# Seven small loads of the opening issued by ScalarE instead of SyncE

## The chip, the cores and the metric

The kernel runs on one core of a Trainium2 chip. The core has TensorE (PE), VectorE (DVE), ScalarE (ACT), GpSimd (POOL) and SyncE (SP); each runs its own list of instructions in order, and they wait for one another on semaphores. DMAs between DRAM and the on-chip memory are issued by an engine's instruction and then run by 16 DMA engines, which all issuers share. SP's DMAs go to the queue that the profile calls q1, ACT's to q10, POOL's to q0. The metric is the device time of one execution in microseconds (us), and lower is better.

## The reference

Two layers of a causal decoder on 256 tokens of width 1024 in float32. What matters here is its start: six modulation vectors come from `silu(c) @ mod_w`, the first layer's input is normalised and modulated, and then meets one wide input projection.

```python
mod = jnp.einsum('bd,lde->lbe', jax.nn.silu(c), mod_w) + mod_b[:, None, :]
for l in range(DEPTH):
    sh_m, sc_m, gt_m, sh_f, sc_f, gt_f = jnp.split(mod[l], 6, axis=-1)
    h = modulate(rms_norm(x, norm_w[l, 0]), sh_m, sc_m)
    if l % 2 == 0:
        y = hgrn2_ssd_mixer(h, ...)   # starts with proj = h @ w_in, 1024 x 6672
    else:
        y = rwkv7_mixer(h, ...)
    x = x + gt_m[:, None, :] * y
    h = modulate(rms_norm(x, norm_w[l, 1]), sh_f, sc_f)
    x = x + gt_f[:, None, :] * grouped_moe(h, router_w, router_b, w1, w3, w2)
return rms_norm(x, final_norm_w)
```

The seven small inputs of this case are `ev_dt_bias` and `ev_a_log` (16 numbers each), `ev_d_skip` (16 numbers, spread to 128 partitions in two loads), the last 16 columns of `ev_w_in` (called `w_dt`, 1024 x 16), `router_w` (1024 x 16) and `router_b` (16 numbers, repeated to 128 partitions). They are first used long after the opening: ACT waits for them at the step that computes `a_neg`, which the trace has at 221 us.

## The kernel before, in words

Weights come in tiles of 128 partitions x 4096 floats (2 MB; each tile is 1024 rows of 2 KB). They land in a ring of six slots, in a fixed order. For the first layer it is mod 0, 1, 2, 3, then in 2, mod 4, in 3, mod 5, in 0, mod 6, in 1, mod 7, in 4, and so on, where "mod j" is 512 columns of `mod_w` and "in j" is 512 columns of `ev_w_in`. I number them T0 (mod 0), T1, T2, T3 (mod 3), T4 (in 2), T5 (mod 4), T6 (in 3), T7 (mod 5), T8 (in 0), T9 (mod 6), T10 (in 1), T11 (mod 7), T12 (in 4). The first six fill the six slots. From T6 on, SP waits (`wait_used`) until the tile that held the slot has been used: T6 waits for mod 0, T7 for mod 1, T8 for mod 2, T9 for mod 3, T10 for in 2. T2 waits for the small vectors that ACT loads at the very start. All tile loads of this part are issued on SP at L537.

SP's list is: the six first tiles, then `load_small()` with its seven DMAs (L541 to L549), then T6 and the rest.

The work around it: ACT issues x and seventeen vectors (L1667, L1673), then computes squares and copies of x (L1691, L1692) and the root of the norm (L1701, L1704), which is `norm_root(0)`. Then `mod_evac(0, bank[6])` waits until PE has multiplied mod 0 to 3 (PE L895) and copies the row out (ACT L1683); PE turns it into columns (L882), DVE makes the modulation gain and scales (L2111), ACT adds the shift (L1712, `norm_shift(0)`), and PE begins the projection with in 2 (PE L862), then in 3, in 0 and in 1 (64 matmul instructions of 128x256 in the records for each tile).

Of the kernel before, what the change touches and what calls it, by code (L numbers as in the profile page):

```python
# [32 lines left out]
P = 128  # L33
D = 1024
S = 256
KB = D // P
# [4 lines left out]
HEAD = 64  # L41
NH = D // HEAD
# [4 lines left out]
IN_COLS = 4 * D + D + XBC + NH  # L47
NE = 16
# [4 lines left out]
SLOTS = 6  # L53
# [53 lines left out]
def trunk(nc, t, out):  # L107
# [30 lines left out]
    with ExitStack() as ctx:  # L138
        def sb(name, shape, dt=F32):
            return ctx.enter_context(nc.sbuf_tensor(name, shape, dt))  # L140

        def sem(name):
            return ctx.enter_context(nc.semaphore(name))
# [12 lines left out]
        def buf(i, n=1):  # L156
            return arena[:, i * BUF:(i + n) * BUF]
# [63 lines left out]
        dt_bias = sb("dt_bias", [NH, 1])  # L221
        a_log = sb("a_log", [NH, 1])
        a_neg = sb("a_neg", [NH, 1])
        dskip = sb("dskip", [P, KB])
        w_dt = buf(9)[:, 8 * P:9 * P].rearrange("p (k n) -> p k n", k=KB)
        router_w = sb("router_w", [P, KB, 2 * NE])
        strip_sum = sb("strip_sum", [P, NE])
        router_b = sb("router_b", [P, NE])
# [7 lines left out]
        small_landed = sem("small_landed")  # L236
# [27 lines left out]
        row_block = lambda ap: ap.rearrange("(k p) n -> p k n", p=P)  # L264
# [226 lines left out]
        def total_of(k):  # L491

            return k + 1 + (k + 1) // 2
# [20 lines left out]
        def _(sp):  # L514
# [21 lines left out]
                for dst, src in srcs:  # L536
                    sp.dma_start(dst, src).then_inc(tile_landed[slot], 16)  # L537

            def load_small():

                sp.dma_start(dt_bias[:], t["ev_dt_bias"].rearrange("a h -> h a")).then_inc(small_landed, 16)  # L541
                sp.dma_start(a_log[:], t["ev_a_log"].rearrange("a h -> h a")).then_inc(small_landed, 16)
                skip = t["ev_d_skip"].rearrange("a (j two) -> two (a j)", two=2)
                for hh in range(2):
                    sp.dma_start(dskip[hh * HEAD:(hh + 1) * HEAD, :],
                                  skip[hh:hh + 1, :].to_broadcast([HEAD, KB])).then_inc(small_landed, 16)
                sp.dma_start(w_dt, row_block(t["ev_w_in"][0])[:, :, IN_COLS - NH:IN_COLS]).then_inc(small_landed, 16)
                sp.dma_start(router_w[:, :, NE:2 * NE], row_block(t["router_w"])).then_inc(small_landed, 16)
                sp.dma_start(router_b[:], t["router_b"].rearrange("(a e) -> a e", a=1).to_broadcast([P, NE])  # L549
                              ).then_inc(small_landed, 16)  # L550

            def wait_used(l, n):

                kind, l_mod, j = plan[l][n][0]
# [28 lines left out]
            def last_unit(l, slot):  # L583
                return max(u for u in range(UNITS) if units[l][u][0] == slot)

            for l in range((NSUB + 1) // 2):
                base = M[l]
                for n, (tile, slot, _) in enumerate(plan[l]):
                    if n >= SLOTS:

                        if tile[0] == "wo":
                            continue
                        wait_used(l, n - SLOTS)
                    elif l == 0 and n == 2:

                        sp.wait_ge(vec_landed, 16 * (len(VEC) - COND))
                    elif l > 0:
                        wait_unit(l - 1, last_unit(l - 1, slot))
                    load(tile, slot)
                    if l == 0 and n == SLOTS - 1:  # L600
                        load_small()
                n_stage = len(plan[l])
                if NSUB < 2 * l + 2:
                    break

                names = ("moe_w1", "moe_w3", "moe_w2")

                def half_load(u, e):

                    pair, kind, h = u // 6, u % 6 // 2, u % 2  # L610
                    rows = 2 if kind == 2 else 4
                    slot = units[l][u][0]
                    src = t[names[kind]][l, 2 * pair + e].rearrange("(p k) n -> p k n", p=P)[:, rows * h:rows * (h + 1), :]
                    dst = weight_half(slot, e).rearrange("p (k n) -> p k n", k=rows)
                    sp.dma_start(dst, src).then_inc(tile_landed[slot], 16)  # L615

                def first_load(slot, halves=(0, 1)):

                    for e in halves:
                        half_load(ORDER[l].index(slot), e)  # L620

                last = [max(n for n in range(n_stage) if n % SLOTS == slot) for slot in range(SLOTS)]
                first_out = places[l, "wo" if l else "out"][0]
                order = sorted(range(SLOTS), key=lambda slot: last[slot])
                for i, slot in enumerate([x for x in order if last[x] < first_out]):

                    wait_used(l, last[slot])
                    if l:

                        sp.wait_ge(ry_full, 5 + i)  # L630
                        if i == 2:
                            sp.wait_ge(u_ready, 16)
                            for n in places[1, "wo"]:
                                load(plan[1][n][0], plan[1][n][1])
                    first_load(slot)
                if l:
                    sp.wait_ge(og_ready, 2)
                else:
                    sp.wait_ge(ob_ready, 1)
                    sp.wait_ge(basics, 3)  # L640
                    for rows in y_dram:
                        sp.dma_start(rows.rearrange("(p r) (c s) -> p (r c) s", r=4, s=S),
                                     zeros.unsqueeze(1).to_broadcast([P, 16, S])).then_inc(base["zeroed"], 16)
                for slot in range(SLOTS, 9):
                    first_load(slot)
                first_load(10, (0,) if l else (0, 1))
                if l:
                    first_load(9, (1,))
                for slot in [x for x in order if last[x] >= first_out]:
                    wait_used(l, last[slot])  # L650
                    first_load(slot)
                if l:
                    first_load(10, (1,))
                else:
                    first_load(9, (1,))
                if not l:
                    sp.wait_ge(base["zeroed"], 16 * LAYERS)
                first_load(9, (0,))

                sp.wait_ge(base["tab_ready"], l + 1)  # L660
                for u in range(POOL_SLOTS, UNITS):
                    wait_unit(l, u - POOL_SLOTS)
                    for e in range(2):
                        half_load(u, e)
# [991 lines left out]
        def _(act):  # L1656
# [24 lines left out]
            def mod_evac(g, row_bank):  # L1681
                act.wait_ge(mod_full, MOD_GROUPS[g][1])
                act.activation(mod_rows[g], row_bank[:], ACT.Copy).then_inc(mod_row, 1)  # L1683
            def norm_root(k, meanwhile=None, dst=norm_rstd):

                act.preload_act_table_set("natural_log_exp_and_others")
                for u in range(4):
                    if k == 0:
                        act.wait_ge(xT_psum, u + 1)
                        flat = lambda x: x[:, 2 * u:2 * u + 2, :].rearrange("p k s -> p (k s)")  # L1690
                        act.activation(flat(squares), bank[u][:], ACT.Square).then_inc(sq_ready, 1)  # L1691
                        act.activation(flat(xT), bank[u][:], ACT.Copy).then_inc(xT_evac, 1)  # L1692
                    else:
                        act.wait_ge(x_ready, 4 * (k - 1) + u + 1)
                        act.activation(squares[:, 2 * u:2 * u + 2, :], xT[:, 2 * u:2 * u + 2, :],
                                       ACT.Square).then_inc(sq_ready, 1)
                if meanwhile:
                    meanwhile()
                act.wait_ge(total_full, total_of(k))
                total = bank[3][:, 0:NT] if meanwhile else norm_total(k)  # L1700
                act.activation(dst, total, ACT.Ln, bias=eps_col[:, 0:1],  # L1701
                               scale=1.0 / (D * (32 if meanwhile else 1))).then_inc(root_ready, 1)
                act.wait_ge(root_ready, 2 * k + 1)
                act.activation(dst, dst, ACT.Exp, scale=-0.5).then_inc(root_ready, 1)  # L1704
# [25 lines left out]
            def pairs_of(i):  # L1730
                return [buf(i)[:, 2 * u * S:(2 * u + 2) * S] for u in range(4)]

            norm_root(0)
            mod_evac(0, bank[6])
            norm_shift(0)
            act.wait_ge(vec_cols, 3)
# [16 lines left out]
            for u in range(4):  # L1753
                n = evac[0]
# [135 lines left out]
            if NSUB >= 3:  # L1890
# [5 lines left out]
                for u in range(4):  # L1896
                    for dst, bias in ((sgT, "od_w_dec0"), (aT, "od_a0")):
                        n = evac[0]
# [831 lines left out]
```

## Time and profile before

| | |
|---|---|
| runs shown | 1120.8, 1120.91, 1117.95 us; median 1120.8 |
| profiled execution, its own time | 1119.43 us |
| its span in the trace | 1117.7 us |
| PE busy | 1025.7 us (92%) |
| DVE, ACT, POOL busy | 420.4, 274.4, 128.0 us |
| mean granted TensorE clock | 0.966 |

The profile is of one execution. "Busy" is the time in which an engine ran instructions; DMA-issuing instructions are listed apart (SPq, ACTq) and not counted as busy. The chain of waits goes back from the last instruction to whatever released each step. A row of the time line gives start, duration, engine, line, operation, output<-input, shape, count, and in brackets the idle time before it and what ended it. For DMA issues the duration is the time that the issuing engine was held, not the transfer; "us to landing" runs from the issue's start to the last byte.

### The profile page before, as it was taken

The numbers are of one execution on the slowest core, as the hardware profiler recorded it, in microseconds if no ns is written. First come the engines' busy times: TensorE is split into PE (matmuls) and PEld (weight loads), VectorE is DVE, ScalarE is ACT, GpSimd is POOL, SyncE is SP. The second block draws the span as 40 slices with busy tenths as digits, with TensorE's granted clock in tenths as the row PEclk, the third lists the DMA queues.
The fourth block names the chain that finished last, engine by engine and source line by source line (L and its number), as shares of the span: only waits on it lengthen the run. The fifth ranks groups of instructions, "written<-read, shape, count | busy, mean of one in ns | idle before, by whom it ended". The sixth has DMA issues, their size and how long they took to land.

```text
span 1117.7 us, 14796 instructions
## 1 busy us (share of the span) xinstructions
PE 1025.7 (92%) x5922; PEld 642.4 (57%) x5922; DVE 420.4 (38%) x930; ACT 274.4 (25%) x495; POOL 128.0 (11%) x164
## 2 busy tenths in 40 slices
PE   4799999999999989999997899999989799997866
PEld 3586688888368743333332688658868433332224
DVE  0334756757641232111211577954351412111013
ACT  2211111153321212211220554243230212211012
POOL 6002131120000021000100204010000200110000
PEclk9899899999989989999999999999989899999999
DMA  9797675626995999999999922000359799999991
GB/s 346 257 387 287 217 261 179 222 85 247 389 407 191 420 400 420 420 420 421 421 418 373 338 76 76 1 2 2 120 225 421 293 418 422 420 421 420 422 410 59
DMA packets 94235, 327.81 MB, mean 293 GB/s; under 512 B 12747, under 2 KB 18311, under 8 KB 69597
## 3 DMA queue, kind: packets, MB, share of 16 engines
q1 hardware_dynamic: 86720, 311.59, 70.9%
q0 software_dynamic: 6112, 12.01, 2.9%
q10 hardware_dynamic: 1340, 3.32, 0.8%
q8 instruction: 47, 0.77, 0.3%
q14 instruction: 16, 0.12, 0.0%
HBM read 320.71 MB, written 15.26 MB: 301 GB/s over the span
## 4 chain that ended last, share of the span: by engine, by line
PE 70%; SPq 13%; DMA 10%; DVE 4%; ACT 1%; issue 1%; ACTq 1%; DVEq 0%
PE bank L862 18%; PE bank L1241 12%; SPq L615 10%; DMA ring<-in_moe_w 8%; PE bank L932 8%; PE bank L1271 6%; PE bank L873 5%; PE bank L1003 2%; PE bank L895 1%; PE bank L1187 1%; PE bank L1538 1%; SPq L537 1%; PE bank L1106 1%; PE bank L1528 1%; PE bank L1446 1%
## 5 line engine op out<-in xcount | busy, mean ns | idle before, releaser
L862 PE MATMUL bank<-arena,ring 128*128 128x256 f32 x960 | 214.6, 385 | 5.9 <-DMA ring<-in_ev_w_in 2.8
L862 PEld LDWEIGHTS bank<-arena,ring 128*128 128x128 f32 x960 | 184.4, 193 | 32.8 <-issue 3.9
L1241 PE MATMUL bank<-ring,arena 128*64 128x512 f32 x640 | 143.3, 599 | 12.2 <-DMA ring<-in_moe_w 12.2
L2472 DVE TENSOR_TENSOR arena<-scratch,bank 128x256 f32<-128x256 f32 x34 | 18.1, 608 | 243.7 <-PE bank L1241 243.7
L1241 PE MATMUL bank<-arena 128*64 128x512 f32 x448 | 100.0, 594 | 7.9 <-DMA arena<-in_moe_w 7.9
L1241 PEld LDWEIGHTS bank<-ring,arena 128*64 128x64 f32 x640 | 46.4, 138 | 105.8 <-issue 96.0
L932 PE MATMUL bank<-arena,ring 128*128 128x256 f32 x384 | 88.0, 392 | 2.9 <-DVE arena L2701 2.9
L932 PEld LDWEIGHTS bank<-arena,ring 128*128 128x128 f32 x384 | 75.3, 197 | 14.4 <-issue 3.6
L1241 PEld LDWEIGHTS bank<-arena 128*64 128x64 f32 x448 | 31.5, 137 | 73.2 <-issue 59.4
L1271 PE MATMUL bank<-ring,arena 128*64 128x512 f32 x256 | 60.9, 625 | 10.3 <-DMA ring<-in_moe_w 7.9
L1271 PE MATMUL bank<-arena 128*64 128x512 f32 x288 | 64.4, 596 | 0.6 <-issue 0.4
L2087 DVE SCALAR_TENSOR_TENSOR arena<-ring,csilu,arena 128x512 f32<-128x512 f32 x77 | 57.9, 752 | 2.7
L873 PE MATMUL bank<-ring,arena 128*128 128x512 f32 x128 | 57.2, 607 | 0.0
L1878 ACT ACTIVATE arena<-bank 128x256 f32<-128x256 f32 x34 | 13.4, 395 | 139.0 <-PE bank L1259 139.0
L2489 DVE TENSOR_SCALAR arena<-bank,here 128x512 f32<-128x512 f32 x17 | 12.8, 751 | 91.4 <-PE bank L1271 91.4
L1271 PEld LDWEIGHTS bank<-ring,arena 128*64 128x64 f32 x256 | 19.5, 142 | 47.1 <-issue 43.6
L749 POOL DMA_INDIRECT arena<-token_rows,moved x17 | 17.5, 1027 | 244.6 <-DVE moved L2480 240.2
L873 PEld LDWEIGHTS bank<-ring,arena 128*128 128x128 f32 x128 | 24.9, 196 | 30.3 <-issue 30.2
L1271 PEld LDWEIGHTS bank<-arena 128*64 128x64 f32 x288 | 20.0, 137 | 37.3 <-issue 35.0
L1745 ACT ACTIVATE arena<-bank 128x512 f32<-128x512 f32 x28 | 16.2, 598 | 100.7 <-PE bank L873 54.4
L1874 ACT ACTIVATE scratch<-bank 128x512 f32<-128x512 f32 x17 | 10.2, 597 | 123.5 <-PE bank L1241 123.5
L2128 DVE SCALAR_TENSOR_TENSOR arena<-bank,modT,arena 128x256 f32<-128x256 f32 x32 | 13.6, 478 | 57.9 <-PE bank L932 52.0
(397 smaller groups left out, 1311.0 us busy)
## 6 DMA issues: line engine op xcount, KB each, us to landing
ring<-in_moe_w SPq DMA_DIRECT2D x106, 1024.0 KB, 24.6
arena<-in_moe_w SPq DMA_DIRECT2D x86, 1024.0 KB, 23.7
ring<-in_mod_w SPq DMA_DIRECT2D x24, 2048.0 KB, 13.2
ring<-in_ev_w_in SPq DMA_DIRECT2D x13, 2048.0 KB, 13.0
ring<-in_od_w_rkv SPq DMA_DIRECT2D x6, 2048.0 KB, 14.7
ring<-in_ev_w_out SPq DMA_DIRECT2D x4, 2048.0 KB, 20.7
expert_rows<-arena SPq DMA_DIRECT2D x2, 2048.0 KB, 11.3
arena<-expert_rows POOLq DMA_DIRECT2D x2, 2048.0 KB, 17.3
```

What stands on the lines that cost most here:

```text
L615: sp.dma_start(dst, src).then_inc(tile_landed[slot], 16)
L749: pool.indirect_dma_start(landing, None, rows_dram, bass.IndirectOffsetOnAxis(ap=moved[:, 0:1], axis=0), bounds_check=S - 1, oob_is_err=Fa ...
L862: mm = pe.matmul(ps[:, c * S:(c + 1) * S], w_cols(slot)[:, k, (2 * half + c) * P:(2 * half + c + 1) * P], src[:, k, :], start=(k == 0), st ...
L873: mm = pe.matmul(ps[:, :], src[:, k, tt * P:(tt + 1) * P], w_cols(slot)[:, k, :], start=(k == 0), stop=(k == KB - 1))
L932: mm = pe.matmul(bank[d // 2][:, (d % 2) * S:(d % 2 + 1) * S], w_rows(slot)[:, kk, d * P:(d + 1) * P], srcs(4 * j + kk), start=(j == 0 and ...
L1003: mm = pe.matmul(ps[:, hh * 64:(hh + 1) * 64], et, right, start=True, stop=True)
L1241: mm = pe.matmul(bank[4 + half][e * C:(e + 1) * C, :], hgT[:, kb, e * C:(e + 1) * C], piece(slot, e, kb), start=(kb == 0), stop=(kb == KB ...
L1271: mm = pe.matmul(bank[6 + half][e * C:(e + 1) * C, :], hidT[:, f, e * C:(e + 1) * C], weight_half(slot, e)[:, v:v + W], start=(f == 0), st ...
L1745: act.activation(dst, bank[n % 4][:], func, **kw).then_inc(proj_evac, 1)
L2087: ins = stt(acc, w_cols(slot)[:, k, :], csilu[:, k:k + 1], acc, ALU.mult, ALU.add)
L2128: ins = stt(xT[:, b, :], bank[b // 2][:, (b % 2) * S:(b % 2 + 1) * S], gt, xT[:, b, :], ALU.mult, ALU.add)
L2472: tt_(hid.rearrange("s (f p) -> s p f", f=FB)[:, :, fs], hsil.rearrange("s (p f) -> s p f", f=FB)[:, :, fs], bank[5][:].rearrange("s (p f) ...
```

## The change

The function `load_small` moves from SP's program to ACT's, with `act.dma_start` in place of `sp.dma_start`; the seven DMAs, their sources, destinations and semaphore are the same. It is called right after `norm_root(0)` and ahead of `mod_evac(0, bank[6])`.

```diff
@@ SP @@
-            def load_small():
-                sp.dma_start(dt_bias[:], t["ev_dt_bias"].rearrange("a h -> h a")).then_inc(small_landed, 16)
...
                     load(tile, slot)
-                    if l == 0 and n == SLOTS - 1:
-                        load_small()
@@ ACT @@
+            def load_small():
+
+                act.dma_start(dt_bias[:], t["ev_dt_bias"].rearrange("a h -> h a")).then_inc(small_landed, 16)
+                act.dma_start(a_log[:], t["ev_a_log"].rearrange("a h -> h a")).then_inc(small_landed, 16)
+                skip = t["ev_d_skip"].rearrange("a (j two) -> two (a j)", two=2)
+                for hh in range(2):
+                    act.dma_start(dskip[hh * HEAD:(hh + 1) * HEAD, :],
+                                   skip[hh:hh + 1, :].to_broadcast([HEAD, KB])).then_inc(small_landed, 16)
+                act.dma_start(w_dt, row_block(t["ev_w_in"][0])[:, :, IN_COLS - NH:IN_COLS]).then_inc(small_landed, 16)
+                act.dma_start(router_w[:, :, NE:2 * NE], row_block(t["router_w"])).then_inc(small_landed, 16)
+                act.dma_start(router_b[:], t["router_b"].rearrange("(a e) -> a e", a=1).to_broadcast([P, NE])
+                              ).then_inc(small_landed, 16)
+
             norm_root(0)
+            load_small()
             mod_evac(0, bank[6])
             norm_shift(0)
```

SP's list before, from its first tile; `ring` is the weight ring, `arena<-in_ev_w_in 128x8x16` is the load of `w_dt`:

```order
L537 DMA ring<-in_mod_w 128x8x512 x4
L537 DMA ring<-in_ev_w_in 128x8x512
L537 DMA ring<-in_mod_w 128x8x512
L541 DMA dt_bias<-in_ev_dt_bias 16x1
L542 DMA a_log<-in_ev_a_log 16x1
L545 DMA dskip<-in_ev_d_skip 64x8x1 x2
L547 DMA arena<-in_ev_w_in 128x8x16
L548 DMA router_w<-in_router_w 128x8x16
L549 DMA router_b<-in_router_b 128x16
L537 DMA ring<-in_ev_w_in 128x8x512
```

SP's list now, at the same place:

```order
L537 DMA ring<-in_mod_w 128x8x512 x4
L537 DMA ring<-in_ev_w_in 128x8x512
L537 DMA ring<-in_mod_w 128x8x512
L537 DMA ring<-in_ev_w_in 128x8x512
L537 DMA ring<-in_mod_w 128x8x512
L537 DMA ring<-in_ev_w_in 128x8x512
```

T5 (the second row of `in_mod_w`) is now followed directly by T6 (in 3).

ACT's list before, from the root of the norm; the row with `modT` is the shift that PE's projection waits for:

```order
L1701 ACTIVATE scratch<-bank,eps_col 128x256
L1704 ACTIVATE scratch<-scratch 128x256
L1683 ACTIVATE arena<-bank 128x512
L1712 ACTIVATE arena<-arena,modT 128x256 x8
L1737 ACTIVATE lb_all<-lb_all 128x24
```

ACT's list now (the file is shorter by fifteen lines ahead of this place, so L1686, L1689, L1668, L1697 and L1736 are the old L1701, L1704, L1683, L1712 and L1737):

```order
L1686 ACTIVATE scratch<-bank,eps_col 128x256
L1689 ACTIVATE scratch<-scratch 128x256
L1720 DMA dt_bias<-in_ev_dt_bias 16x1
L1721 DMA a_log<-in_ev_a_log 16x1
L1724 DMA dskip<-in_ev_d_skip 64x8x1 x2
L1726 DMA arena<-in_ev_w_in 128x8x16
L1727 DMA router_w<-in_router_w 128x8x16
L1728 DMA router_b<-in_router_b 128x16
L1668 ACTIVATE arena<-bank 128x512
L1697 ACTIVATE arena<-arena,modT 128x256 x8
L1736 ACTIVATE lb_all<-lb_all 128x24
```

All seven DMAs now stand between the root of the norm and the copy of the modulation row.

## Rows read from the trace of the kernel before

**Rows 1.** First part of the page: busy time of PE.

```profile
PE   1025.7 (92%) x5922; PEld 642.4 (57%) x5922; DVE 420.4 (38%) x930; ACT 274.4 (25%) x495; POOL 128.0 (11%) x164
```

**Rows 2.** Chain of waits (start, duration, what), opening, and one later tile.

```profile
...
25.45 5.24 SPq L541
...
34.70 2.56 SPq L547
...
37.30 3.81 SPq L548
...
41.16 5.26 SPq L549
...
46.46 8.62 DMA ring<-in_ev_w_in
...
164.86 13.87 PE bank L862 x64
```

**Rows 3.** Time line of PE, 25 to 60 us.

```profile
29.11 1.92 PE L895 MATMUL bank<-ring,arena 128*32 128x512 f32 x16 [3.29 <-DMA ring<-in_mod_w]
...
35.52 16.84 PE L862 MATMUL bank<-arena,ring 128*128 128x256 f32 x64 [2.70 <-ACT arena L1712]
55.12 5.24 PE L862 MATMUL bank<-arena,ring 128*128 128x256 f32 x16 [2.76 <-DMA ring<-in_ev_w_in]
```

**Rows 4.** Groups of PE by line and form, 55.1 to 98.4 us.

```profile
L862 PE MATMUL bank<-arena,ring 128*128 128x256 f32 x192 | 43.2, 389 | 2.8 <-DMA ring<-in_ev_w_in 2.8
```

**Rows 5.** Time line of ACT, 20 to 46 us.

```profile
21.08 0.42 ACT L1704 ACTIVATE scratch<-scratch 128x256 f32<-128x256 f32 x1
31.10 0.60 ACT L1683 ACTIVATE arena<-bank 128x512 f32<-128x512 f32 x1 [9.61 <-PE bank L895]
34.47 3.30 ACT L1712 ACTIVATE arena<-arena,modT 128x256 f32<-128x256 f32 x8 [2.77 <-DVE arena L2111]
```

**Rows 6.** Stretches: length, busy us of engines, PEclk, DMA share, GB/s.

```profile
30.00:32.00 2.00, 1.28 (x15) 0.38 (x7) 0.00 (x0) 0.60 (x1) 0.00 (x0) 1.00 1.05 387
...
40.00:42.00 2.00, 2.00 (x8) 1.66 (x7) 1.24 (x2) 0.00 (x0) 0.00 (x0) 0.71 0.09 6
...
54.00:56.00 2.00, 0.88 (x2) 0.79 (x3) 0.00 (x0) 0.00 (x0) 0.00 (x0) 0.70 1.05 390
56.00:58.00 2.00, 2.00 (x6) 1.56 (x6) 0.00 (x0) 0.00 (x0) 0.00 (x0) 0.50 1.06 389
```

**Rows 7.** Time lines of ACT's issues (first, last of 18) and of SP.

```profile
1.36 0.45 ACTq L1667 DMA_DIRECT2D arena<-in_x  x1
...
8.02 0.32 ACTq L1673 DMA_DIRECT2D arena<-in_od_ln_b  x1
...
47.56 4.45 SPq L537 DMA_DIRECT2D ring<-in_ev_w_in  x1
```

**Rows 8.** What SP's queue waited for: total us, times, longest.

```profile
SPq L537 <- DMA arena<-in_od_ln_b: 13.3, 1, 13.3
```

**Rows 9.** DMA queues: packets, MB, share; 2 to 5.4 us.

```profile
q1 hardware_dynamic: 501, 1.03, 85.3%
```

**Rows 10.** The same, 5.9 to 9.9 us.

```profile
q10 hardware_dynamic: 286, 1.01, 63.7%
q1 hardware_dynamic: 296, 0.61, 39.5%
```

**Rows 11.** The same, 38 to 49 us: the seven small loads.

```profile
DMA packets 3586, 0.61 MB, mean 55 GB/s; under 512 B 3360, under 2 KB 3360, under 8 KB 3586
...
q1 hardware_dynamic: 3586, 0.61, 34.7%
```

**Rows 12.** The same, 39 to 43 us.

```profile
DMA packets 768, 0.06 MB, mean 15 GB/s; under 512 B 748, under 2 KB 748, under 8 KB 768
```

**Rows 13.** The same, 47.6 to 52.01 us.

```profile
DMA packets 703, 1.29 MB, mean 292 GB/s; under 512 B 76, under 2 KB 76, under 8 KB 703
```

**Rows 14.** DMA issues and their us to landing: T3, issued at 15.64 us.

```profile
ring<-in_mod_w SPq DMA_DIRECT2D x1, 2048.0 KB, 13.4
```

**Rows 15.** The same: T4, issued at 16.27 us.

```profile
ring<-in_ev_w_in SPq DMA_DIRECT2D x1, 2048.0 KB, 19.0
```

More of the change, by code:

```diff
@@ L537, in load @@
                     sp.dma_start(dst, src).then_inc(tile_landed[slot], 16)
-            def load_small():
-                sp.dma_start(dt_bias[:], t["ev_dt_bias"].rearrange("a h -> h a")).then_inc(small_landed, 16)
[L542 to L550, printed above, removed]
             def wait_used(l, n):
```

## The prediction

> **What bounds the kernel now.** I read the page first: PE is busy 92% of the span [rows 1], so time is won only where PE stands still or runs at the lower clock. Then the chain of waits of the opening: from 25.45 us it runs along SP's issues of the small loads and ends with the load of T6 (in 3), issued at 46.46 and landed 8.62 us later [rows 2]. That looks like 21.0 us (46.46 less 25.45) to be had. The time line of PE shows what these 21.0 us cost: PE worked on in 2 from 35.52 to 52.36 beside them and then stood 2.76 us until T6 had landed at 55.1 [rows 3]. [...] The next three tiles took 43.2 us [rows 4], where a tile at full clock takes 13.87 [rows 2], so 41.6 for three: 1.6 us lost. The stretch from 40 to 42 us, where DMA moved 6 GB/s [rows 6], tells why T6 was late.
>
> The other chain that starts PE runs through ACT: its first wait is 9.61 us long and ends at 31.10, when PE has the product of mod 3; ACT's copy, a PE step, DVE's scaling and ACT's shift follow, and PE starts in 2 at 35.52 [rows 3, 5]: 4.42 us from that copy's start to PE's. This chain has no slack.
>
> **What is removed.** With SP's seven issues gone, T6 follows T5 at 25.4. Its slot was freed by mod 0, which PE has used by then. T5 and T6 need 5.4 us each at the 387 GB/s of [rows 6] (2.1 MB), and the q1 stream no longer stops, so T6 lands near 46 plus whatever the small packets take, well ahead of the end of in 2 (52.4 or later). T7 to T9 stand behind it, and their slots are free by then. T10 waits for the end of in 2 and has two tiles of PE work (28 us) to land. So the pause and its clock go: 2.76 + 1.6 = 4.4 us, as long as in 2 starts at 35.52. Put otherwise, the old kernel behaves as one whose projection starts at 35.52 + 4.4 = 39.9 and never pauses. The change wins or loses by where its start lies against 39.9.
>
> **What is added: the same packets, on another queue.** From 38 to 49 us 3360 packets under 512 B ran [rows 11]: the small loads are 16 + 16 + 512 + 512 + 1024 + 1024 + 128 = 3232 elements or short rows, 202 for each of 16 DMA engines, plus a completion for each load. They were busy 34.7% of 11 us, 3.8 us; less 226 large packets at 85 ns (2048 B at 387/16 GB/s), 1.2 us over 16 engines, that leaves 2.6 us, or 12.5 ns a packet. So beside the stream they cost it at most 2.6 us in all. T3 landed at 15.64 + 13.4 = 29.0 and T4 at 16.27 + 19.0 = 35.3 [rows 14, 15]. How q10 and q1 share is in [rows 10]: 286 packets against 296, one for one. A pair of a large and a small packet is 85 + 12.5 = 98 ns. A queue that joins is served late: x was issued at 1.36 [rows 7], and until 5.4 only q1 had packets [rows 9]. Taking about 3.3 us from the first issue at 21.55 (ACT's root ends at 21.50 [rows 5]; the ends are 1 and 4 us), q10 is served from 24.9. By 29 some 40 small packets per engine have passed, 0.5 us; by 35 just over 100, 1.4 us. The first delays mod 3 and through it the start of in 2 to 36.0; the second makes T4 land at 36.7, and that is the later one.
>
> **What is added: ACT's time.** Seven issues stand in the 9.61 us wait. ACT's 18 issues at the start took 0.28 to 0.6 us each ([rows 7] for the first and last); seven of them would be 3 us and hidden. But those were short queues. On SP, dt_bias, 0.1 KB, held the engine 5.24 us, and router_b 5.26 [rows 2]: an issue ends only when the one before it has been written out, and a queue takes only so many packets. How many: T8's issue ended at 52.01 [rows 7]; ahead of it lay T6 and T7, 130 per engine with completions, and from 47.6 to 52.01 some 627 large packets had gone [rows 13], 39 per engine. That leaves 91. Take 94 for the limit (the same count at dt_bias gives that). On q10 the packets per engine are 1 + 1 + 32 + 32 + 64, with completions 135 up to w_dt, and 200 up to router_w. So router_w's issue ends when 135 - 94 = 41 have drained, router_b's when 200 - 94 = 106 have. At 98 ns a packet, because q1 is now always full, 106 take 10.4 us: ACT is free at 24.9 + 10.4 = 35.3, not 31.1, and the copy of the modulation row waits behind router_b's issue. PE starts in 2 4.42 us later, at 39.7. Against 39.9 that is a gain of 0.2 us.
>
> Both ends for this unmeasured stall: nothing, if the issues stay at 0.4 us; then T4's landing at 36.7 decides, and the change gains 3.2 us. Or the 21.0 us that the same issues took on SP [rows 2], so ACT free at 42.5, in 2 at 46.9 and a loss of 7.0 us. I take 35.3, which lies between, because both the limit and the one-for-one sharing are counted in rows near this place.
>
> **The sum.** -4.4 + 4.2 = -0.2 us, against the profiled execution's own 1119.43: 1119.2. That execution lies 1.4 us under the median of the runs shown (1120.8), so a median of about 1120.5. Everything later in the program waits on this start through PE, so the sign and size carry through.
>
> **Rivals.**
> A, the forecast: the stall eats the gain; net -2.4 to +2 as q10 is first served between 22.7 and 27.
>
> B, ACT doesn't stall: the small packets drain quicker than one per large packet, or the limit is higher. For it: ACT's 18 issues ran at 0.3 us although SP had given T0 and T1 (130 per engine) by 1.9 us (15.23, when T2 goes, less 13.3 [rows 8]). Against it: those 18 never put 94 on q10. [...] Price: -3.2, so 1116.2 on the profiled execution's basis and 1117.6 as a median. [...]
>
> C, slower: the 4-byte elements of dskip block the DMA engine. From 39 to 43 us 748 short packets went [rows 12], 47 per engine, 85 ns each, though only 12.5 were busy. If that time can't be overlapped with q1, the first 66 cost 170 ns a pair and the next 40 some 115: 15.8 us, ACT free at 40.7, in 2 at 45.1, and a loss of 5.2 us: 1124.6, as a median 1126.0. It decides as soon as ACT is free later than 39 us or T4 lands later than 43. For it: router_b's long issue with the queue nearly alone. Against it: the low busy share, which leaves room for the other queue.
>
> D, the queues share one writer of descriptors, and each of ACT's issues waits behind a tile of SP's: seven times 5.3 us, ACT free at 58.6, a loss of 23 us: 1142. Against it the issues of [rows 7], beside a q1 that held two tiles.
>
> [...]
>
> **How the numbers follow.** A 0.53, B 0.20, C 0.19, D 0.04, something else 0.04. 0.3% is 3.4 us and about what a measurement of this kernel can tell from no change. B lies on that bound: half of it counts as faster, with the low edge of A and part of the rest 0.17. C and D, with the upper edge of A, are slower: 0.25. The rest is 0.58. The range goes from B's median less 1.5 (1116) to C's plus 0.6 (1126.6); A alone is 1118 to 1122.7.
>
> **What would show it.** After the root of the norm ACT's issues of dt_bias to w_dt are short, router_w's ends near 29 and router_b's near 35; the copy of the row starts there; PE starts in 2 at 39 to 40, and in 3 follows without a pause at full clock. In B that copy starts before 32. In C ACT is free only after 39. I am wrong in the whole frame if PE pauses ahead of in 3 again, or if the start moves and the end doesn't.

## The result and the profile after

| | kernel before | changed kernel |
|---|---|---|
| median | 1117.95 us (7 runs) | 1126.2 us (7 runs) |
| ratio of times | | 1.0058, 95% interval 1.0032 to 1.0084 |
| profiled execution, its own time | 1119.43 us | 1126.2 us |
| span | 1117.7 us | 1124.4 us |

The change makes the kernel 0.3 to 0.8% slower. (The ratio is not the quotient of the two medians; that is 1.0074 and lies in the interval too.) I had forecast no change, with a median of about 1120.5 us; the time lies in the stated range, at the place that rival C named (a median of 1126.0), but the case I held likeliest failed.

The chain of waits of the opening, after (start, duration, what). It answers to [rows 2]:

```profile
21.93 0.65 ACTq L1724
...
22.61 0.64 ACTq L1726
...
23.29 8.98 ACTq L1727
...
32.30 8.25 ACTq L1728
...
40.59 0.61 ACT arena L1668
...
41.24 1.91 PE bank L867 x8
```

(Line numbers are those of the changed kernel: L880 is the old L895, L867 the old L882, L847 the old L862.) The chain no longer runs through SP. It runs through ACT, which is held 8.98 us by router_w's issue and 8.25 us by router_b's, and begins the copy of the modulation row (L1668) only then. The time line of PE after, against [rows 3]:

```profile
31.61 3.64 PE L880 MATMUL bank<-ring,arena 128*32 128x512 f32 x16 [6.24 <-DMA ring<-in_mod_w]
41.24 1.89 PE L867 MATMUL bank<-strip_sum,arena 128*128 128x16 f32 x8 [6.00 <-ACT arena L1668]
45.83 29.52 PE L847 MATMUL bank<-arena,ring 128*128 128x256 f32 x126 [2.70 <-ACT arena L1697]
```

PE starts in 2 at 45.83 in place of 35.52. The pause ahead of in 3 is gone, as forecast. The pieces of the chain that hold all four tiles (in 2, in 3, in 0, in 1) and what follows:

```profile
45.83 57.58 PE bank L847 x256
103.41 13.73 PE bank L858 x32
```

The four tiles take 57.58 us. Before, they took from 35.52 to 98.35, 62.8 us, so 5.25 are won there; 10.31 are lost ahead of them, and at the end of in 1 the changed kernel is 5.06 us late. From there to the first expert tile both run alike: the chain reaches it at 402.66 us against 397.47, 5.19 late.

Where the 10.31 come from is in the DMA queues. From 24 to 37 us, after (packets, MB, share):

```profile
q1 hardware_dynamic: 1286, 2.60, 62.5%
q10 hardware_dynamic: 1090, 0.00, 4.1%
```

and from 37 to 40 us:

```profile
q1 hardware_dynamic: 531, 1.06, 92.5%
q10 hardware_dynamic: 530, 0.03, 11.9%
```

In the second stretch 33 pairs (one packet of each queue) per engine passed in 3 us, about 90 ns each, much as counted from [rows 10] and [rows 11]. In the first, 13 us passed only 68 small packets per engine, and q1 moved 2.60 MB where 387 GB/s [rows 6] would have moved 5.0. The first stretch holds the dskip packets. The stretches show it too (PEclk, DMA share and GB/s end each row); in [rows 6] the stream ran at 387 GB/s from 30 to 32 us:

```profile
28.00:30.00 2.00, 0.00 (x0) 0.00 (x0) 0.00 (x0) 0.00 (x0) 0.00 (x0) 0.90 0.58 171
...
34.00:36.00 2.00, 1.25 (x8) 0.00 (x0) 0.00 (x0) 0.00 (x0) 0.00 (x0) 0.50 0.54 148
```

### The profile page after: what moved, and what is told of

Same layout as the page of the kernel before. It is cut to its first block, busy times and chain, and to the rows that moved or that the text cites. A ratio compares the mean times of both kernels' runs of the same rounds, so it can differ in the third digit from the quotient of the medians.

```text
span 1124.4 us, 14796 instructions
## 1 busy us (share of the span) xinstructions
PE 1025.8 (91%) x5922; PEld 640.0 (57%) x5922; DVE 419.8 (37%) x930; ACT 274.4 (24%) x495; POOL 127.9 (11%) x164
## 4 chain that ended last, share of the span: by engine, by line
PE 71%; SPq 11%; DMA 9%; DVE 4%; ACTq 2%; ACT 1%; issue 1%; DVEq 0%
PE bank L847 19%; PE bank L1226 11%; SPq L600 11%; PE bank L917 8%; DMA ring<-in_moe_w 6%; PE bank L1256 6%; PE bank L858 5%; DMA arena<-in_moe_w 3%; PE bank L988 2%; PE bank L880 1%; PE bank L1172 1%; PE bank L1523 1%; PE bank L817 1%; PE bank L1091 1%; ACTq L1727 1%
## 5 line engine op out<-in xcount | busy, mean ns | idle before, releaser
L847 PE MATMUL bank<-arena,ring 128*128 128x256 f32 x960 | 212.2, 383 | 3.1 <-ACT arena L1697 2.7
L847 PEld LDWEIGHTS bank<-arena,ring 128*128 128x128 f32 x960 | 182.9, 192 | 29.1 <-issue 3.9
L1256 PE MATMUL bank<-ring,arena 128*64 128x512 f32 x256 | 61.6, 631 | 10.5 <-DMA ring<-in_moe_w 8.1
## 6 DMA issues: line engine op xcount, KB each, us to landing
ring<-in_ev_w_in SPq DMA_DIRECT2D x13, 2048.0 KB, 10.5
```

Of the source, the lines that this page charges most:

```text
L847: mm = pe.matmul(ps[:, c * S:(c + 1) * S], w_cols(slot)[:, k, (2 * half + c) * P:(2 * half + c + 1) * P], src[:, k, :], start=(k == 0), st ...
L1256: mm = pe.matmul(bank[6 + half][e * C:(e + 1) * C, :], hidT[:, f, e * C:(e + 1) * C], weight_half(slot, e)[:, v:v + W], start=(f == 0), st ...
```

## The experiments

In all of them "copy" is ACT's copy of the modulation row, and "start" is PE's start of in 2. The kernel before has 31.10 and 35.52, the changed one 40.59 and 45.83. The openings of single executions differ by about 1 us (the root of the norm ends between 20.3 and 22.0), and PE's clock in them differs too: the kernel before and the two versions below whose small loads come late on SP have the same opening, but from 28 to 30 us PE was granted 1.00, 0.93 and 0.64 of its clock, and their starts are 35.52, 36.82 and 36.90.

**dskip as rows.** The source of the 4-byte packets taken away.

```diff
-                    act.dma_start(dskip[hh * HEAD:(hh + 1) * HEAD, :],
-                                   skip[hh:hh + 1, :].to_broadcast([HEAD, KB])).then_inc(small_landed, 16)
+                    act.dma_start(skip_row[hh * HEAD:(hh + 1) * HEAD, :],
+                                   t["ev_d_skip"].to_broadcast([HEAD, NH])).then_inc(small_landed, 16)
...
+            for hh in range(2):
+                act.activation(dskip[hh * HEAD:(hh + 1) * HEAD, :], skip_row[hh * HEAD:(hh + 1) * HEAD, hh:NH:2], ACT.Copy)
```

> The changed kernel, but each half of dskip is loaded as whole rows of 16 floats (64 packets of 64 B in place of 512 of 4 B), and ACT picks the even or odd columns beside the exponential of a_log. Theory E (4-byte packets hold the DMA engines): q1 no longer falls to 165 GB/s between 26 and 37 us. Up to router_w there are 1+1+4+4+64+64 packets per engine with 6 completions, 144, and router_b's issue ends when 144-94=50 have drained: at 98 ns a pair from 24.3, near 29, inside ACT's wait. ACT's copy of the modulation row starts at 31 to 32, PE starts in 2 at 36 to 37 with no pause ahead of in 3; against the kernel before -2 to -4 us in the first 100 us. Theory N (the number of packets alone, each pair costing 185 ns as seen in the changed kernel whatever the size): 50 pairs take 9.3 us, ACT free near 34, PE starts near 39, -1 us.

Measured: median 1117.7 us against 1120.78 for the kernel before beside it, ratio 0.9971 (0.9952 to 0.999). The time line of ACT:

```profile
23.18 6.82 ACTq L1728 DMA_DIRECT2D router_b<-in_router_b  x1
33.26 0.60 ACT L1669 ACTIVATE arena<-bank 128x512 f32<-128x512 f32 x1 [12.97 <-PE bank L881]
```

ACT is free at 30.0, inside its wait, as E has it and N hasn't. The start, 38.50, is about 2 us later than expected: the copy waits for PE, whose product of mod 3 came after a wait of 4.73 us at half the clock (PEclk 0.50 from 30 to 34 us, 1.00 in the kernel before):

```profile
29.55 3.64 PE L881 MATMUL bank<-ring,arena 128*32 128x512 f32 x16 [4.73 <-DMA ring<-in_mod_w]
```

3.64 us against 1.92 in [rows 3]. One thing did not fit E: q1 and q10 had a slow stretch here also, from 25 to 27 us (q1 moved 0.43 MB, 215 GB/s), with no 4-byte elements of dskip left.

**dskip last.** The same packets in another order.

```diff
             def load_small():
...
+                skip = t["ev_d_skip"].rearrange("a (j two) -> two (a j)", two=2)
+                for hh in range(2):
+                    act.dma_start(dskip[hh * HEAD:(hh + 1) * HEAD, :],
+                                   skip[hh:hh + 1, :].to_broadcast([HEAD, KB])).then_inc(small_landed, 16)
```

(the same four lines go from ahead of w_dt to behind router_b)

> The changed kernel with ACT's issues in another order: dt_bias, a_log, w_dt, router_w, router_b, then the two dskip loads. The same packets and bytes. With a limit of 94 per engine router_b's issue ends after 40 have drained, the first dskip's after 49, the second's after 82; before the dskip packets all are 64 B. Theory E: 98 ns a pair, so ACT is free at 24.3+8.0=32.3 and PE starts in 2 near 37; q1 falls to half its rate only after 38 us, when in 2 has landed. T6 (in 3) lands near 54, just before in 2 is done. Against before -2 to -3 us at the end of in 1. Theory N: 82 pairs of 185 ns, ACT free near 39.5, PE start near 44.

Measured: median 1116.93 us, ratio 0.996 (0.9937 to 0.9982). The time line of ACT:

```profile
23.25 5.90 ACTq L1724 DMA_DIRECT2D router_b<-in_router_b  x1
29.18 3.57 ACTq L1728 DMA_DIRECT2D dskip<-in_ev_d_skip  x2
32.92 0.60 ACT L1668 ACTIVATE arena<-bank 128x512 f32<-128x512 f32 x1 [11.20 <-PE bank L880]
```

ACT is free at 32.75, expected 32.3; the start is 38.16, expected near 37 (PE again had the product of mod 3 at half the clock, 3.64 us with a PEclk of 0.50 from 30 to 34 us). The order alone turns a loss into a gain. That fits the limit of about 94 packets per engine and a pair of 90 to 99 ns for all but dskip's packets.

**dskip twice.** The suspected cost doubled, into an unused tile.

```diff
+                for hh in range(2):
+                    act.dma_start(dskip_b[hh * HEAD:(hh + 1) * HEAD, :],
+                                   skip[hh:hh + 1, :].to_broadcast([HEAD, KB])).then_inc(small_landed, 16)
```

> The changed kernel with the two dskip loads issued twice (the second pair into an unused tile): 1024 more packets of 4 B, 66 per engine with completions. router_b's issue ends when 266-94=172 have drained. Theory E: 132 four-byte pairs at 185 ns and 40 at 95 ns, 28.2 us from 24.3: ACT free at 52.5, 12 us after the changed kernel's 40.55, and q1 at half rate for twice as long. Theory N': if a pair cost 98 ns and the changed kernel's delay had another source, only 6.5 us later, 47.

Measured: one run, 1131.99 us. ACT's last issue, in the time line:

```profile
44.58 8.17 ACTq L1732 DMA_DIRECT2D router_b<-in_router_b  x1
```

It ends at 52.75; E said 52.5. The start is 58.03. From 38 to 49 us q1 moved 1.81 MB, 165 GB/s, in 898 packets of q10 and 900 of q1: 196 ns a pair. Twice the dskip packets take twice the time, so it is these packets that are slow, and not the others behind them.

**Small loads late on SP.** The part "what is removed" alone: nothing on ACT.

```diff
-                    if l == 0 and n == SLOTS - 1:
+                    if l == 0 and n == 12:
                         load_small()
```

> The kernel before, but SP issues the seven small loads after T12 (in 4) instead of after T5, just ahead of the long wait for DVE (mod 5 used, 92 us); nothing on ACT. If the term 'what is removed' was right, PE starts in 2 at 35.5 as before, in 3 follows without a pause at full clock, and the end of in 1 comes 4.4 us sooner, at 94. The small loads hold SP from about 75 to 95, where it waited anyway; T13 and T14 come up to 4 us later but aren't needed before 119 and 126. If instead an earlier T6 only moves the wait to another tile, the gain is under 2 us.

Measured: median 1116.66 us, ratio 0.9976 (0.9948 to 1.0004). Time line of PE and the chain:

```profile
28.77 2.75 PE L895 MATMUL bank<-ring,arena 128*32 128x512 f32 x16 [3.76 <-DMA ring<-in_mod_w]
...
36.82 25.54 PE L862 MATMUL bank<-arena,ring 128*128 128x256 f32 x110 [2.70 <-ACT arena L1712]
```

```profile
36.82 57.05 PE bank L862 x256
93.86 13.73 PE bank L873 x32
```

The end of in 1 comes 4.49 us sooner than before (93.86 against 98.35); expected was 4.4, although the start was 1.3 us later than expected (the product of mod 3 fell in part on the lower clock in this execution: 2.75 us, with a PEclk of 0.93 from 28 to 30 us and 0.50 from 30 to 32). The four tiles took 57.05 us in place of 62.83, so 5.8 us were won in them, and 5.25 in the changed kernel. The removed part was sized rightly to within about 1.4 us, and the wait didn't move to another tile. SP is held from 66.7 to 83.7 by the loads and waits for DVE till 87.7 all the same.

**Only the short loads on ACT.** The shared DMA engines without the stall of ACT. ACT issues dt_bias, a_log and dskip; the other three go to SP behind T12.

```diff
+            def load_wide():
+                sp.dma_start(w_dt, row_block(t["ev_w_in"][0])[:, :, IN_COLS - NH:IN_COLS]).then_inc(small_landed, 16)
+                sp.dma_start(router_w[:, :, NE:2 * NE], row_block(t["router_w"])).then_inc(small_landed, 16)
+                sp.dma_start(router_b[:], ...).then_inc(small_landed, 16)
...
+                    if l == 0 and n == 12:
+                        load_wide()
```

> The changed kernel, but ACT issues only dt_bias, a_log and the two dskip loads; w_dt, router_w and router_b are issued by SP after T12. So q10 gets 68 packets per engine, under the limit of 94, and ACT isn't held: its last issue ends near 23.5. The 4-byte packets still share the engines with q1. Theory E: q1 falls to about 165 to 200 GB/s from 26 to 37 us as in the changed kernel; ACT's copy of the modulation row starts at 35 to 36 (when PE has mod 3, not when ACT is free), T4 lands near 41, and that landing starts in 2 at about 41, 5 us before the changed kernel's 45.83. End of in 1 near 98.3, level with the kernel before. Theory S (the stall of ACT is all of the loss): in 2 starts at 37.

Measured: median 1120.78 us against 1120.02, ratio 1.0007 (0.9987 to 1.0028). The time line of PE:

```profile
30.35 3.30 PE L889 MATMUL bank<-ring,arena 128*32 128x512 f32 x16 [4.62 <-DMA ring<-in_mod_w]
...
40.56 21.77 PE L856 MATMUL bank<-arena,ring 128*128 128x256 f32 x91 [5.15 <-DMA ring<-in_ev_w_in]
```

The start is at 40.56 and is released by the landing of in 2, as E said (41). The copy came at 33.69, earlier than my 35 to 36. The end of in 1 is at 97.95, level with the kernel before. So of the changed kernel's 10.3 us ahead of in 2, the slow packets on the shared engines cost 5.0 by delaying T4, and ACT's stall, which lasts longer still, adds the other 5.3. These are single executions, whose starts differ by up to 1.4 us with the same opening, so the halves are known to about that. The first alone eats the gain.

**Size or address.** Two runs on what makes dskip's packets slow. Both put two loads of 64 x 8 packets in dskip's place on ACT, into an unused region, and load dskip itself on SP behind T12.

```diff
# far4: 4-byte elements, every one from another place
+                    act.dma_start(probe[hh * HEAD:(hh + 1) * HEAD, :],
+                                  t["mod_w"][0][hh * HEAD:(hh + 1) * HEAD, 0:512:64]).then_inc(small_landed, 16)
# same64: 64-byte packets, all from the same 16 floats
+                    act.dma_start(probe[hh * HEAD:(hh + 1) * HEAD, :].rearrange("p (k n) -> p k n", k=KB),
+                                  t["ev_d_skip"].unsqueeze(1).to_broadcast([HEAD, KB, NH])).then_inc(small_landed, 16)
```

> The changed kernel, but in the place of the two dskip loads ACT issues two loads of the same shape, 64 x 8 elements of 4 B, into an unused region, from 64 rows of mod_w at steps of 256 B, so that no two packets read the same 64 B of DRAM; dskip itself is loaded by SP after T12. Theory W (packets of 4 B are slow whatever they read, as in a write of a part of a line): q1 at half rate for 10 us, ACT free near 40.5, as in the changed kernel. Theory H (dskip is slow because all 16 engines read the same 64 bytes again and again): a pair costs 98 ns, ACT free at 24.3+10.4=34.7 and q1 above 340 GB/s throughout.

> As the run before it, but the two loads in dskip's place are 64 x 8 packets of 64 B that all read the same 16 floats of ev_d_skip. Theory H: as slow as dskip, ACT free near 40.5 and q1 at half rate from 26 to 37 us. Theory W: 98 ns a pair, ACT free near 34.7 and q1 above 340 GB/s.

Measured: 1117.5 us (far) and 1123.79 us (same), one run each. ACT's issues in the far one:

```profile
28.62 5.72 ACTq L1737 DMA_DIRECT2D router_b<-in_router_b  x1
34.39 0.60 ACT L1678 ACTIVATE arena<-bank 128x512 f32<-128x512 f32 x1 [13.72 <-issue]
```

and in the one with the same source:

```profile
33.32 7.85 ACTq L1737 DMA_DIRECT2D router_b<-in_router_b  x1
41.21 0.60 ACT L1678 ACTIVATE arena<-bank 128x512 f32<-128x512 f32 x1 [19.51 <-issue]
```

The queues from 24 to 37 us, far:

```profile
q1 hardware_dynamic: 2254, 4.55, 97.1%
q10 hardware_dynamic: 2074, 0.07, 11.9%
```

and same:

```profile
q1 hardware_dynamic: 1384, 2.80, 66.2%
q10 hardware_dynamic: 1017, 0.06, 4.4%
```

Size is not the cause. Packets of 4 bytes from different places cost what any small packet costs: in the far kernel 2074 packets of q10 passed from 24 to 37 us and q1 kept 350 GB/s. Packets of 64 bytes that all read the same 64 bytes are as slow as dskip's: 1017 passed, and q1 fell to 215 GB/s (1090 and 200 in the changed kernel). It also fits the short slow stretch in "dskip as rows", whose 128 packets read the same 16 floats. My theory E had the right loads and the wrong property of them. In the far kernel ACT and PE do what the prediction's case A said: ACT is free at 34.34 (35.3 was forecast) and the start is 38.80 (39.7 was); the end of in 1 is at 96.34, 2.0 us before the kernel before, where A had 0.2.

These two runs leave a rival open: every slow load in them reads `ev_d_skip`, so the place of that tensor could be the cause and not the repetition. The traces have a second load of the same kind, `router_b`: 128 packets of 64 bytes that all read the same 16 floats, of another tensor. The counts that follow go by the start times of single packets, all engines together. In the kernel before, dskip's 4-byte packets passed at 108 to 123 a us from 39 to 45 us, and the rate stayed there while other engines had already gone on to the 64-byte rows of w_dt and router_w. Those rows, whose sources differ, reached 662 a us from 46 to 47. Then router_b's 128 packets took 1.3 us, 94 a us (113, 110 and 107 in the three kernels that issue it late on SP). The pages show the turn: 748 short packets from 39 to 43 us [rows 12], and from 43 to 47 us

```profile
DMA packets 2064, 0.11 MB, mean 28 GB/s; under 512 B 2064, under 2 KB 2064, under 8 KB 2064
```

So it is the repetition, whichever the tensor, and it acts as one limit of about 110 packets a us for the 16 engines together; beside q1's stream dskip's packets passed at 78 to 98 a us (27 to 35 us in the changed kernel). A repeated source alone does no harm below that limit. In the changed kernel router_b's packets run from 49.1 to 50.7 us, and from 49 to 50 q1 keeps the rate that it had beside other small packets (171 from 48 to 49):

```profile
q1 hardware_dynamic: 172, 0.35, 97.3%
q10 hardware_dynamic: 136, 0.01, 10.6%
```

The 128 packets went at 80 a us, spread out because the engines came to them at different times. That this spread is why they did no harm is argued, not tested. Nor does a run tell whether it is the same 64 bytes that matter or a somewhat wider piece of memory.

**Late on SP, and dskip as rows.** Both edits above on the kernel before.

> The run in which SP issues the small loads after T12, with the one source of slow packets also gone: dskip is loaded as 128 rows of 64 B in place of 1024 packets of 4 B, and ACT picks the columns later. If the slow reads of the same 64 bytes matter only where another queue or a needed tile waits behind them, the opening is that of the run with late loads: PE starts in 2 near 36.5, no pause, end of in 1 near 93.9, and the time is 0.2 to 0.4% below the kernel before, as there; SP is held for the small loads some 3 to 6 us less (17.0 us there), which nobody waits for.

Measured: median 1115.19 us against 1118.82, ratio 0.9968 (0.9939 to 0.9997). SP's last small issue:

```profile
75.17 3.15 SPq L549 DMA_DIRECT2D router_b<-in_router_b  x1
```

The start is 36.90 (expected 36.5), the end of in 1 at 95.02, 3.3 us sooner than before and 1.1 us later than expected since the four tiles took 58.11 us here. SP is held 10.5 us for the small loads in place of 17.0. Its median is the lowest of all, but it was measured beside a kernel before of 1118.82; by the ratio dskip last (0.996) is ahead. The intervals of the four faster versions overlap, and I don't rank them. Three of those intervals lie below 1 (dskip as rows, dskip last, and this one): these versions beat the kernel before, and so the changed one.

## Why the prediction was wrong

- **Removed: right.** 4.4 us for the pause and its clock, granted at 0.70 and then 0.50 [rows 6]. Small loads late on SP gave 4.49 at the end of in 1, and 3.33 with dskip as rows; no other tile took over.
- **One packet for one: right.** 531 and 530 packets in the 3 us after 37. Equal counts alone would also come from turns of several packets on both queues, but the start times of single packets in the changed kernel show turns of one: from 27 to 37 us some 820 of the 838 q10 packets, chance coincidences taken off, have a q1 packet that starts at one fixed distance, 2 to 4 ns, before their end.
- **The limit of a queue: right.** With 94, counted from [rows 7] and [rows 13], router_w's issue should end after 41 packets per engine and router_b's after 106. With the right duration of a pair, ACT came free where this count put it: 32.75 for 32.3 (dskip last), 52.75 for 52.5 (dskip twice), 34.34 for 34.7 (far), 30.0 for 29 (dskip as rows). Counted without any duration, q10 had started 107.5 packets per engine when ACT came free in the changed kernel (106 by the limit), 76.6 for 82 in dskip last, 170.4 for 172 in dskip twice, 101.6 for 106 in far, 50.4 for 50 in dskip as rows. The same counts show what the prediction says of an issue and the one before it. I take the packets per engine, completions included, of all loads ahead of ACT's issue, less those that q10 had started when the issue ended. With fewer than 80 of them an issue took 0.3 to 0.7 us. The issues that were held ended with 90 and 93 (router_w and router_b in the changed kernel), 96, 97 and 100 (dskip last), 97, 90, 92 and 96 (dskip twice), 95 and 98 (far), 89 and 95 (same), 94 (dskip as rows). With the issue's own packets counted in, the same ends give anything from 102 to 160. On SP, dt_bias has two packets per engine with its completion, and in the 5.24 us that it was held q1 started 1024 packets, 64 per engine, as many as the rows of a tile: the engine waited for the tile ahead of it.
- **The failed step: "At 98 ns a packet, because q1 is now always full, 106 take 10.4 us".** They took 16.3 us, from about 24.3 to 40.55. A pair of 90 to 99 ns holds for packets with sources of their own; the 66 dskip packets of each engine read one and the same 64 bytes and took about 185 ns a pair. The sum's +4.2 us was thus +10.3 at the start of in 2, and -0.2 became +5.06 at the end of in 1. The row to weigh heavier was [rows 12], which I gave only to rival C: 47 packets per engine in 4 us with the queue nearly alone, at a busy share of 13.0% (q1, 39 to 43 us). I read the low share as room for the other queue. It wasn't: in the changed kernel q1's share fell with it, to 62.5%. The row also mixes 467 packets of 4 bytes with 281 of 64 bytes, and the next 4 us passed 2064 short ones: the slow packets stood out in the trace before the change.
- **"T4 lands at 36.7": wrong for the same reason.** The landing of T4 released the start at 40.56 in the kernel with only the short loads on ACT, so even without a stall there was no gain.
- **Rival C: its price was right, in part by luck, its reason half.** ACT free at 40.7 (40.55 measured), start 45.1 (45.83), 1126.0 (1126.2). The first match is two errors that offset: it had 170 ns for the first 66 pairs and 115 for the next 40, where 185 and about 90 were measured. The last one is luck too: on the basis of the profiled execution C said 1124.6, a loss of 5.2 us, and the loss there was 6.8. The rest of the start is PE's step of the modulation, 1.89 us at a clock of 0.50 against 1.06 us at 1.00 in the kernel before. But size was not the reason. Rival D was wrong: dt_bias to w_dt were issued in 0.3 to 0.7 us each.
- **Rival B: wrong.** Its copy would have started before 32; it started at 40.59, since ACT was free only at 40.55. The small packets did not drain quicker than one per large packet: 530 beside 531, and some 820 of 838 turns of a single row, as told above.
- **A slip in case A.** Its upper edge took q10 as first served at 27, but the stated latest lag, 4 us after 21.55, gives 25.6 and a net of +0.5, not +2. Nothing in the outcome hangs on it: q10 was first served at 24.0.
- **Carry-through: as said, roughly.** 5.06 us at the end of in 1, 5.19 at the first expert stage, 6.7 in the span. The last 1.5 us arise between the first expert stage and the end. They are smaller than what two executions of one kernel differ by, and no run here tells whether the change has a part in them.

## What to carry to other kernels

A DMA issue isn't free for the engine that gives it: ACT's took 0.3 to 0.7 us with room in the queue and 8.98 and 8.25 us without. Count packets per DMA engine against what its queue takes before the issue holds the engine (89 to 100 in these traces), at the rate at which the *shared* engines will drain them, and never put the last issues ahead of work on the critical path. Look at what the packets read as well: many packets that read the same few bytes make a slow load (here about 110 a us for all engines together) that halves the stream beside it (148 to 189 GB/s from 26 to 36 us in the changed kernel, against 387 without such packets), and it should be issued where nothing needed comes behind it, or turned into few rows. A queue that is slow at a low busy share (here 15 GB/s at 13.0%) is a warning, not spare room.

## What the runs showed of the hardware that I had not expected

- A long series of packets (64 per engine) that all read the same 64 bytes of DRAM took about 185 ns in a pair with a 2 KB packet of the other queue, whether 4 or 64 bytes long; with sources of their own 90 to 99 ns. q1 then ran at 148 to 189 GB/s in place of 387. With nothing beside them such packets passed at about 110 a us for all 16 engines together, both dskip's and router_b's, so they are served as if one after another; at which place on the way, these traces don't tell. router_b's 8 per engine cost the stream nothing visible: 172 packets of q1 from 49 to 50 us, 171 in the us before.
- The granted clock differs from one execution to another at the same place. At 117.6 and 113.1 us PE waits 2.09 us for DVE in the kernel before and in the one with late loads. In the stretches of the first the granted clock then falls to 0.61 and 0.51 (PEclk is the third number from the end):

```profile
119.00:122.00 3.00, 2.31 (x11) 2.34 (x12) 2.89 (x5) 0.00 (x0) 0.00 (x0) 0.61 0.00 0
122.00:130.00 8.00, 8.00 (x28) 6.00 (x28) 7.80 (x9) 0.00 (x0) 1.89 (x1) 0.51 0.42 132
```

and in the second it stays at 1.00:

```profile
119.00:122.00 3.00, 3.00 (x8) 1.33 (x8) 2.93 (x3) 0.00 (x0) 2.14 (x1) 1.00 0.00 0
122.00:130.00 8.00, 8.00 (x20) 3.47 (x19) 7.86 (x10) 0.60 (x1) 0.00 (x0) 1.00 0.82 286
```

The steps there (32 matmul instructions at L1003, 32 at L873) took 7.06 and 15.63 us in the first, 3.76 and 13.95 in the second: 5.0 us between two executions. No edit touches this step. Over the ten traces the clock fell at this step in eight and stayed in two, late loads and dskip twice; it fell in late loads with dskip as rows, whose start is within 0.1 us of late loads. There is one trace of each kernel, so that the edit has no part in it is likely, not shown. But the times of one kernel go with its clock: among the 29 runs of the kernel before, the fastest (1110.94 us) had a mean granted clock of 0.972 and the slowest (1127.35) of 0.960. So a gain of 4 us needs many runs.
